# Seven of eight input tiles kept on chip through three jobs, and six output jobs moved beside the sums

## The chip, the cores and the metric

The kernel runs on all eight cores of one Trainium2 chip, without communication between them. Each core has a matrix engine (PE, with a separate weight load, PEld), a vector engine (DVE), a scalar engine (ACT), a general engine (POOL) and a queue that issues DMAs (SP); ACT and POOL issue some DMAs too. The on-chip memory has 128 partitions, PE writes into eight PSUM banks of 128 x 512 numbers. The metric is the device time of the slowest core in microseconds.

## The reference

One residual block over a sequence of 1024 tokens of 2048 features, in float32. One projection feeds eight parts; one branch is a grouped diagonal state-space scan (S5), the other chunkwise retention; both are gated, projected, merged, projected again and added to the input.

```python
h = rms_norm(x, norm_pre)
u_s, z_s, q, k, v, z_r, gl_s, gl_r = split(h @ w_in)   # 1024,1024,512,512,1024,1024,2048,2048 columns
y_s = s5_mixer(u_s, ...) * silu(z_s)                   # 64 groups of 16, state 64, scan over all tokens
y_r = retention(q, k, v) * silu(z_r)                   # 8 heads, chunks of 64, rotary q and k
m = sigmoid(gl_s) * (y_s @ w_proj_s5) + sigmoid(gl_r) * (y_r @ w_proj_ret)
x = x + rms_norm(m @ w_out, norm_post)
```

## The kernel before

Each core owns 128 tokens and computes their output alone. What its tokens need of the past (the keys, and the S5 input u) it computes itself for a window of 1024 tokens that ends with its own.

**Precision.** A float32 operand is split into a head (ACT, line 869 for x with the gain, 871 for weights) and a rest (DVE, 1142 for x, 1144 for weights); each product is three matmuls of 512 columns (`three`, lines 1472 to 1474). An entry is one 512 KB load, a pair of 128 x 512 tiles: of the weight stream ("w"), of x transposed ("x"), or of x by rows ("r"). SP loads entries in their order into `raw`, a ring of 8 (the rest is written over the raw values); heads have a ring of 5.

**Steps.** A table made by `lay_steps` lists 256 steps; every engine walks it in the same order, and PE raises `step_done` after each. The window jobs come first: k0 (keys, first half of the window), u1, u2 (u of the first half, two blocks of columns), u3, u4, k5 (second half). Each has 8 steps of 24 matmuls, and each step loads one w and one x entry; so the same x tiles of a half are loaded and split three times. In k0 and u3 the x tiles are also squared (ACT, 878) and summed (DVE, 1175) for the norm. Then come the m jobs, m0 to m3 (sums of keys times x, 4 steps each, 84 matmuls), v0 and v1 (values), and 27 own jobs, numbered 0 to 26, on the core's 128 tokens; an own step has 6 matmuls and one w entry. Own jobs 0 to 7 are spread among the others. Three of them (gates) are stored to memory by ACT and loaded back later (`SPILLED`), since their place on chip was taken.

**What hangs beside the steps.** `TURN_AT` gives eight places at which PE turns a window part that POOL has computed (`turn_window`, 16 matmuls); POOL's `window_part(j)` waits for the turn before it, and `m3_part(j)` makes another table of the same size and stores it. `scan_factors` is some 47 small POOL instructions. `STEP_IN_AT` gives eight places at which PE multiplies such a part with u (`step_inputs`, 16 matmuls), from two 512 KB loads that SP issues once the one before is used; the first of them waits until all eight m3 parts are made (`m3_ready`). ACT and DVE then copy the states. POOL scans the first half of the groups (a tree) after state part 4, and all the rest (tree, then a chain of 28 short links) after part 8; lines 730 to 735 and 547. After the scan POOL makes `lags_lo` and gates the retention output, and only then PE can run the shifts, the S5 outputs and what follows.

In the names of this text, step 103 is the step of the old table before which the eighth `step_inputs` stands; in the new table it is step 98.

## Time and profile before

| | |
|---|---|
| times of three runs | 845.6, 851.95, 853.29 us, median 851.95 |
| profiled execution: span of the slowest core (4) | 852.2 us |
| spans of all cores | 841.6 to 852.2 us; core 0: 849.2 us |
| PE, DVE, ACT, POOL busy in core 4 | 777.3, 628.5, 432.6, 446.8 us |
| read from HBM, written | 179.25 MB, 14.42 MB |

The page gives one span for the profiled execution and no time around it; the span of its slowest core lies within 0.3 us of the median of the runs. Cores 4 to 7 ran part of this execution at a lower TensorE clock, so the stages are read on core 0.

### The profile page before, as it was taken

To read this page: it belongs to the slowest core of one execution; us is meant where nothing else is said; L and a number is where in the kernel's file an instruction comes from. 1 tells how busy PE (TensorE), PEld (TensorE's weight loads), DVE (VectorE), ACT (ScalarE), POOL (GpSimd) and SP (SyncE) were. 2 spreads that over 40 slices of the span, in tenths; PEclk is the share of its full clock that TensorE was granted. 3 is DMA by queue.
4 is the path that set the end of the run, shared out by engine and by line. 5 is a ranking of instruction groups with operands and counts; after the bars stand their busy time and mean duration, and the time that the engine had idled before them with its cause. 6 is when DMAs were issued, how large, how long until landed. Compare 5 with 4: busy or idle time off the path is not lost.

```text
span 852.2 us, 9657 instructions; the slowest of 8 cores (841.6 to 852.2 us)
## 1 busy us (share of the span) xinstructions
PE 777.3 (91%) x3570; PEld 641.0 (75%) x3570; DVE 628.5 (74%) x555; ACT 432.6 (51%) x505; POOL 446.8 (52%) x455
## 2 busy tenths in 40 slices
PE   7999997999786988999998999999976999999995
PEld 5888876888565876778886888888755899876763
DVE  4677988367999778956868666997655743688985
ACT  5554432355341554455355465555673655576674
POOL 5888997379795756400029707999983100011100
PEclk7888887888786999999998999999997999999998
DMA  7648655569444999899676685888974899699994
GB/s 205 206 167 257 197 187 148 173 186 224 158 142 103 288 276 263 252 280 274 195 227 195 200 244 175 254 251 266 279 256 135 253 301 299 219 306 320 313 326 120
DMA packets 70351, 194.31 MB, mean 228 GB/s; under 512 B 23184, under 2 KB 23456, under 8 KB 69920
## 3 DMA queue, kind: packets, MB, share of 16 engines
q1 hardware_dynamic: 48672, 172.01, 65.8%
q0 software_dynamic: 3408, 12.51, 4.7%
q10 hardware_dynamic: 18224, 9.18, 4.1%
q8 instruction: 28, 0.46, 0.2%
q14 instruction: 19, 0.16, 0.1%
HBM read 179.25 MB, written 14.42 MB: 227 GB/s over the span
## 4 chain that ended last, share of the span: by engine, by line
PE 54%; DVE 15%; POOL 14%; DMA 10%; issue 4%; ACT 2%; DVEq 0%; ACTq 0%; POOLq 0%
PE psum L1472 16%; PE psum L1473 15%; PE psum L1474 15%; DMA raw<-in_wstream 7%; DVE rests L1142 6%; DVE rests L1144 5%; POOL state L735 4%; POOL scan_t L730 4%; POOL state L547 4%; POOL scan_t L731 3%; PE psum L1779 2%; PE psum L1778 2%; PE psum L1660 1%; DMA raw<-in_xT 1%; DVE square_sum L1175 1%
## 5 line engine op out<-in xcount | busy, mean ns | idle before, releaser
L1144 DVE TENSOR_TENSOR rests<-raw,heads 128x1024 fp32r<-128x1024 f32 (+1 forms) x256 | 370.7, 1470 | 112.4 <-ACT heads L871 110.1
L871 ACT ACTIVATE heads<-raw 128x1024 fp32r<-128x1024 f32 (+1 forms) x256 | 266.2, 1050 | 209.4 <-PE psum L1474 115.0
L1472 PE MATMUL psum<-heads 128*128 128x512 f32 x376 | 163.1, 434 | 29.5 <-DVE rests L1142 29.1
L1473 PE MATMUL psum<-heads,rests 128*128 128x512 f32 x376 | 160.4, 427 | 0.0
L1474 PE MATMUL psum<-rests,heads 128*128 128x512 f32 x376 | 160.2, 426 | 0.0
L1142 DVE SCALAR_TENSOR_TENSOR rests<-raw,gain_sb,heads 128x512 fp32r<-128x512 f32 x96 | 109.3, 1178 | 62.4 <-ACT squares L878 33.8
L869 ACT ACTIVATE heads<-raw,gain_sb 128x512 fp32r<-128x512 f32 x96 | 64.1, 715 | 142.8 <-issue 101.8
L1472 PEld LDWEIGHTS psum<-heads 128*128 128x128 f32 x376 | 80.2, 213 | 50.7 <-DVE rests L1142 33.5
L1472 PE MATMUL psum<-heads,xown_hi 128*128 128x512 f32 x240 | 96.1, 400 | 0.4 <-ACT gate_stage L950 0.4
L1473 PE MATMUL psum<-heads,xown_lo 128*128 128x512 f32 x240 | 94.3, 393 | 0.0
L1474 PE MATMUL psum<-rests,xown_hi 128*128 128x512 f32 x240 | 93.9, 391 | 0.0
L1474 PEld LDWEIGHTS psum<-rests,heads 128*128 128x128 f32 x376 | 80.1, 213 | 16.9
L1473 PEld LDWEIGHTS psum<-heads,rests 128*128 128x128 f32 x376 | 80.4, 214 | 15.7
L730 POOL TENSOR_TENSOR tree_t<-state,scan_re 128x448 f32<-128x448 f32 x7 | 10.7, 1533 | 83.9 <-DVE state L1251 83.5
L1474 PEld LDWEIGHTS psum<-rests,xown_hi 128*128 128x128 f32 x240 | 45.4, 189 | 9.9
L1472 PEld LDWEIGHTS psum<-heads,xown_hi 128*128 128x128 f32 x240 | 45.6, 190 | 8.9 <-ACT gate_stage L950 0.8
L1473 PEld LDWEIGHTS psum<-heads,xown_lo 128*128 128x128 f32 x240 | 45.6, 190 | 7.6
L1472 PE MATMUL psum<-kz_hi,heads 128*128 128x512 f32 x112 | 45.3, 405 | 5.0 <-DVE state L1251 4.2
L730 POOL TENSOR_TENSOR scan_t<-state,scan_re 128x64 f32<-128x64 f32 (+1 forms) x35 | 30.4, 869 | 33.1 <-DVE state L1251 30.4
L1473 PE MATMUL psum<-kz_hi,rests 128*128 128x512 f32 x112 | 44.5, 397 | 0.0
L1474 PE MATMUL psum<-kz_lo,heads 128*128 128x512 f32 x112 | 44.3, 396 | 0.0
L547 POOL TENSOR_TENSOR small<-small 128x64 f32<-128x64 f32 x56 | 31.0, 554 | 4.6
(244 smaller groups left out, 1322.2 us busy)
## 6 DMA issues: line engine op xcount, KB each, us to landing
raw<-in_wstream SPq DMA_DIRECT2D x240, 512.0 KB, 6.5
raw<-in_xT SPq DMA_DIRECT2D x48, 512.0 KB, 6.5
raw<-in_xrow SPq DMA_DIRECT2D x12, 512.0 KB, 6.9
turned<-u_stage ACTq DMA_DIRECT2D x16, 256.0 KB, 6.8
m2d<-m_stage ACTq DMA_DIRECT2D x8, 512.0 KB, 5.4
m3d<-m_stage POOLq DMA_DIRECT2D x8, 512.0 KB, 5.5
u_ring<-turned SPq DMA_DIRECT2D x8, 512.0 KB, 5.2
m_ring<-m2d SPq DMA_DIRECT2D x8, 512.0 KB, 6.6
```

The source lines that it names most:

```text
L547: then(pool.tensor_tensor(dst, a, b, op))
L730: pool.tensor_tensor(t0, state[:, src, :, groups], re, ALU.mult).then_inc(pool_step, 1)
L731: pool.tensor_tensor(t1, state[:, src, :, groups], im, ALU.mult).then_inc(pool_step, 1)
L735: add = pool.tensor_tensor(state[:, dst, :, groups], state[:, dst, :, groups], t1[:, :, ::-1, :], ALU.add)
L869: done = A.activation(dst[:, k, :], src[:, k, :], ACT.Copy, scale=gain_sb[:, f:f + 1])
L871: done = A.activation(dst[:, 0:tiles, :], src[:, 0:tiles, :], ACT.Copy)
L1142: done = V.scalar_tensor_tensor(dst[:, k, :], src[:, k, :], gain_sb[:, f:f + 1], hi[:, k, :], ALU.mult, ALU.subtract)
L1144: done = V.tensor_tensor(dst[:, 0:tiles, :], src[:, 0:tiles, :], hi[:, 0:tiles, :], ALU.subtract)
L1472: T.matmul(bank, a_hi, b_hi, start=first, stop=False)
L1473: T.matmul(bank, a_lo, b_hi, start=False, stop=False)
L1474: return T.matmul(bank, a_hi, b_lo, start=False, stop=last)
L1778: T.matmul(bank, m1[:, g].rearrange("p t h -> p (t h)"), u_own[:, g, :], start=True, stop=False)
```

## The change

Of each half's eight x tiles, seven stay on chip, split, through the half's three jobs: an x entry of tiles 0 to 6 is listed only in k0 and u3, and tile 7 in every job. That is 20 x entries instead of 48. A resident x tile has its own places for head and rest, so its raw place is free once it is split. While the tiles are resident the raw ring has 6 places and the head ring 3. `lay_rings` gives each entry the place that comes free first. Own jobs 0 to 2 stood among the steps of u4 and k5 and jobs 3 to 5 beside m1 to m3; all six stand beside m1 to m3 now, 16 own steps to each; their order and banks are new, the three gates are no longer stored and loaded back, x of the own tokens is loaded by ACT's queue and scaled by ACT and DVE instead of POOL. The turns and step inputs have new places, POOL makes its parts in strict alternation, and `scan_factors` stands between the last two m3 parts. The scratch memory of POOL's DMAs is 8192 bytes.

```diff
-OWN_JOBS = ([("gr", 0), ("gr", 1), ("gr", 2), ("zr", 0), ("zr", 1), ("zs", 0), ("q", 0), ("zs", 1), ("gr", 3)]
+OWN_JOBS = ([("zr", 0), ("gr", 0), ("zr", 1), ("gr", 1), ("zs", 0), ("gr", 2), ("q", 0), ("zs", 1), ("gr", 3)]
-EARLY_BANKS = (7, 7, 3, 3, 7, 3, 6, 7)
-SPILLED = 3
+EARLY_BANKS = (3, 2, 7, 6, 3, 2, 6, 7)
+RESIDENT = 7
...
-            add(what, job, i, ("w", W_BASE[what] + 8 * c + i, 2), ("x", 8 * half + i, 2))
-            if job == 4:
-                for n in ((), (0, 1, 2), (3, 4, 5), (6, 7), (8, 9, 10), (11, 12, 13), (14, 15), ())[i]:
-                    add_own(n // 8, n % 8)
-            if job == 5:
-                for n in ((), (0,), (1,), (2,), (3, 4), (5, 6), (7,), ())[i]:
-                    add_own(2, n)
+            x = [("x", 8 * half + i, 2)] if job % 3 == 0 or i >= RESIDENT else []
+            add(what, job, i, ("w", W_BASE[what] + 8 * c + i, 2), *x)
...
-                for own in ((0, 1), (2, 3, 4), (5, 6, 7), ())[i]:
-                    add_own(m + 2, own)
+                for own in (range(5), range(5, 11), range(11, 16), ())[i]:
+                    add_own(2 * (m - 1) + own // 8, own % 8)
...
+def tile_done(half, i):
+    return window_at(8 * (3 * half + 2) + i) + 1
+
+def lay_rings():
+    raws, raw_heads, splits = [], [], []
+    raw_free, head_free = [(0, None)] * (RAW_RING - 2) + [(tile_done(1, 2), None)] * 2, [
+        (0, None)] * (HEADS_RING - 2) + [(tile_done(1, 3), None)] * 2
+    narrow = tile_done(1, 3)
+    for e, (_, _, _, t) in enumerate(ENTRIES):
+        wide = t >= narrow + 2
+        n = RAW_RING if wide else RAW_RING - 2
+        slot = min(range(n), key=lambda r: (raw_free[r][0], r))
+        raws.append((slot, raw_free[slot][1], raw_free[slot][0]))
+        if resident(e):
+            raw_heads.append(None)
+            splits.append(splits[-1])
+        else:
+            h = min(range(HEADS_RING if wide else HEADS_RING - 2), key=lambda r: (head_free[r][0], r))
+            raw_heads.append((h, head_free[h][0]))
+            splits.append(max(head_free[h][0], splits[-1] if splits else 0))
+            head_free[h] = (t + 1, e)
+        raw_free[slot] = (splits[-1] if resident(e) else t + 1, e)
+    return raws, raw_heads, splits
...
-TURN_AT = {window_at(n): j for j, n in enumerate((21, 23, 26, 29, 34, 35, 36, 38))}
-STEP_IN_AT = {t: j for j, t in enumerate([window_at(n) for n in (44, 46)] + [nth("m", n) for n in (3, 5, 7, 9, 11, 13)])}
+TURN_AT = {window_at(n): j for j, n in enumerate((25, 27, 29, 34, 36, 38, 41, 43))}
+STEP_IN_AT = {t: j for j, t in enumerate(nth("m", n) for n in (1, 2, 3, 5, 7, 9, 11, 13))}
...
+        def wait_raw_free(engine, e):
+            prior, steps = RAWS[e][1:]
+            if prior is not None and resident(prior):
+                engine.wait_ge(rest_ready, prior + 1)
+            elif steps:
+                engine.wait_ge(step_done, steps)
...
-            for j in range(3):
+            window_part(0)
+            for j in range(1, 8):
                 window_part(j)
+                m3_part(j - 1)
             scan_factors()
-            m3_part(0)
-            window_part(3)
...
+            m3_part(7)
```

How the change moves instructions is shown at three places. First SP's queue from its start; `in_wstream` is a w entry, `in_xT` an x entry. Before:

```order
L453 DMA raw<-in_wstream 128x1024
L453 DMA raw<-in_xT 128x1024
L453 DMA raw<-in_wstream 128x1024
L453 DMA raw<-in_xT 128x1024
L453 DMA raw<-in_wstream 128x1024
L453 DMA raw<-in_xT 128x1024
L453 DMA raw<-in_wstream 128x1024
L453 DMA raw<-in_xT 128x1024
L453 DMA raw<-in_wstream 128x1024 [waits step_done]
L453 DMA raw<-in_xT 128x1024 [waits step_done]
```

And now:

```order
L501 DMA raw<-in_wstream 128x1024
L501 DMA raw<-in_xT 128x1024
L501 DMA raw<-in_wstream 128x1024 [waits rest_ready]
L501 DMA raw<-in_xT 128x1024
L501 DMA raw<-in_wstream 128x1024 [waits rest_ready]
L501 DMA raw<-in_xT 128x1024
L501 DMA raw<-in_wstream 128x1024 [waits rest_ready]
L501 DMA raw<-in_xT 128x1024
L501 DMA raw<-in_wstream 128x1024
L501 DMA raw<-in_xT 128x1024 [waits step_done]
```

Eight loads stood free at the start; now the third, the fifth and the seventh wait until the x tile before them is split, because the place that an x tile leaves is taken again while others are still unused.

The second place is SP's queue through job m1 (`in_xrow` is an entry of the m steps, `u_ring` and `m_ring` the two loads of a step input). Before:

```order
L453 DMA raw<-in_xrow 128x512 [waits step_done]
L453 DMA raw<-in_xrow 128x1024 [waits step_done]
L453 DMA raw<-in_wstream 128x1024 [waits step_done] x2
L453 DMA raw<-in_xrow 128x1024 [waits step_done]
L453 DMA raw<-in_wstream 128x1024 [waits step_done] x3
L467 DMA u_ring<-turned 128x1024 [waits u_own_taken,step_in_full]
L468 DMA m_ring<-m2d 128x1024
L453 DMA raw<-in_xrow 128x1024 [waits step_done]
L453 DMA raw<-in_wstream 128x1024 [waits step_done] x3
```

And now, from the load of m0's last step on:

```order
L501 DMA raw<-in_xrow 128x512 [waits step_done]
L501 DMA raw<-in_xrow 128x1024 [waits step_done]
L515 DMA u_ring<-turned 128x1024 [waits m3_ready,m2_stored,u_stored]
L516 DMA m_ring<-m2d 128x1024
L501 DMA raw<-in_wstream 128x1024 [waits step_done] x4
L515 DMA u_ring<-turned 128x1024 [waits u_own_taken,step_in_full]
L516 DMA m_ring<-m2d 128x1024
L501 DMA raw<-in_wstream 128x1024 [waits step_done]
L515 DMA u_ring<-turned 128x1024 [waits u_own_taken,step_in_full]
L516 DMA m_ring<-m2d 128x1024
L501 DMA raw<-in_xrow 128x1024 [waits step_done]
```

The first three step inputs, which stood in k5 and at m0's end, follow one another in m0 now, and between two m entries stand five or six w entries instead of two or three.

The third place is POOL's end of the tables, before the first tree. Before:

```order
L720 TENSOR_TENSOR m_stage<-m_stage,win_tmp 128x1024 [waits pool_step]
L722 DMA m3d<-m_stage 128x1024 [waits m3_ready]
L547 TENSOR_TENSOR m_stage<-cc_p,pow_re 128x1024 [waits m3_stored]
L547 TENSOR_TENSOR win_tmp<-cc_q,pow_im 128x1024 [waits pool_step]
L720 TENSOR_TENSOR m_stage<-m_stage,win_tmp 128x1024 [waits pool_step]
L722 DMA m3d<-m_stage 128x1024 [waits m3_ready]
```

And now:

```order
L750 COPY turner<-cc_p 128x8x16 [waits m2_full,pool_step]
L592 TENSOR_TENSOR m_stage<-cc_p,pow_re 128x1024 [waits m3_stored,window_ready]
L592 TENSOR_TENSOR win_tmp<-cc_q,pow_im 128x1024 [waits pool_step]
L765 TENSOR_TENSOR m_stage<-m_stage,win_tmp 128x1024 [waits pool_step]
L767 DMA m3d<-m_stage 128x1024 [waits m3_ready]
L706 COPY scan_re<-pow_re 64x32
L587 TENSOR_SCALAR scan_im<-pow_im 64x32 [waits pool_step]
```

Four m3 parts in a row ended the tables; now the last window part, one m3 part, the scan factors and the last m3 part do, the first of them bound to PE's turn before it.

## Rows read from the trace of the kernel before

**Rows 1.** Slowest core, first 281 us: busy PE, PEld, DVE, ACT, POOL, clock.

```profile
0.00:281.00 281.00, 253.08 (x948) 206.38 (x949) 212.85 (x177) 112.75 (x146) 217.83 (x246) 0.78 0.61 182
```

**Rows 2.** Stages of core 0: k0, u1, u2, u3, u4, k5, then m1, m2.

```profile
core 0: us, PE busy (x) PEld busy (x) DVE busy (x) ACT busy (x) POOL busy (x), PEclk, DMA share, GB/s
0.00:58.33 58.33, 51.47 (x209) 40.45 (x210) 39.17 (x45) 32.63 (x40) 43.44 (x72) 0.94 0.69 211
58.33:103.10 44.77, 43.80 (x193) 35.96 (x193) 38.26 (x51) 21.20 (x29) 39.33 (x67) 1.00 0.86 257
103.10:166.81 63.71, 51.39 (x225) 42.28 (x225) 47.15 (x30) 21.40 (x29) 58.87 (x42) 0.92 0.58 166
166.81:239.03 72.22, 59.82 (x235) 47.59 (x235) 65.10 (x37) 29.47 (x38) 62.86 (x60) 0.86 0.53 168
239.03:341.32 102.29, 79.98 (x353) 65.67 (x353) 76.79 (x55) 40.87 (x51) 57.78 (x28) 0.90 0.65 220
341.32:405.74 64.42, 59.74 (x273) 48.16 (x273) 44.85 (x42) 30.58 (x36) 7.70 (x4) 1.00 0.87 267
...
426.58:460.72 34.14, 33.80 (x164) 28.27 (x164) 24.45 (x20) 19.45 (x21) 19.66 (x13) 1.00 0.71 232
460.72:500.25 39.53, 35.38 (x164) 29.44 (x164) 28.95 (x26) 20.90 (x23) 22.53 (x16) 0.96 0.59 206
```

**Rows 3.** Waits of core 0 in total: us, times, longest us.

```profile
PE psum L1472 <- DVE rests L1142: 40.1, 16, 8.7
PE psum L1762 <- POOL y_row L833: 14.8, 1, 14.8
```

**Rows 4.** Core 0 by stage: v0 and v1, and the end of the scan.

```profile
532.69:599.65 66.96, 66.96 (x385) 58.92 (x385) 59.62 (x46) 37.33 (x39) 63.43 (x61) 1.00 0.79 251
...
630.70:665.90 35.20, 20.44 (x83) 16.61 (x83) 16.29 (x19) 13.56 (x18) 12.95 (x26) 0.81 0.52 166
```

**Rows 5.** Core 0: a window step, an own step, a turn (PE busy alone, PEclk, DMA).

```profile
63.77:69.21 5.44, 5.44 (x25) 4.50 (x25) 5.34 (x9) 3.10 (x5) 4.76 (x9) 1.00 0.69 191
...
484.85:486.21 1.36, 1.36 (x7) 1.13 (x7) 1.36 (x2) 1.06 (x1) 0.00 (x0) 1.00 0.96 383
...
280.00:290.00 10.00, 2.12 (x16) 1.00 0.77 269
```

**Rows 6.** DVE groups of core 0, 162 to 179 us: POOL on small tables.

```profile
L1142 DVE SCALAR_TENSOR_TENSOR rests<-raw,gain_sb,heads 128x512 fp32r<-128x512 f32 x6 | 4.2, 749 | 4.5 <-ACT squares L878 4.5
...
L1144 DVE TENSOR_TENSOR rests<-raw,heads 128x1024 fp32r<-128x1024 f32 x2 | 2.5, 1226 | 0.0
```

**Rows 7.** DVE groups of core 0, 186 to 215 us: POOL on parts.

```profile
L1142 DVE SCALAR_TENSOR_TENSOR rests<-raw,gain_sb,heads 128x512 fp32r<-128x512 f32 x5 | 13.7, 2778 | 0.0
L1175 DVE TENSOR_TENSOR square_sum<-square_sum,squares 128x1024 f32<-128x1024 f32 x3 | 9.5, 3164 | 0.0
L1144 DVE TENSOR_TENSOR rests<-raw,heads 128x1024 fp32r<-128x1024 f32 x3 | 8.1, 2709 | 0.0
```

**Rows 8.** DMA issues of core 0, us to landing: 18 to 60 us, then 74 to 92.

```profile
raw<-in_wstream SPq DMA_DIRECT2D x8, 512.0 KB, 3.3
raw<-in_xT SPq DMA_DIRECT2D x8, 512.0 KB, 5.1
...
raw<-in_xT SPq DMA_DIRECT2D x4, 512.0 KB, 10.8
```

**Rows 9.** ACT groups of core 0, 20 to 60 us: heads of x, squares.

```profile
L869 ACT ACTIVATE heads<-raw,gain_sb 128x512 fp32r<-128x512 f32 x14 | 9.4, 716 | 16.0 <-issue 16.0
...
L878 ACT ACTIVATE squares<-raw 128x1024 f32<-128x1024 f32 x6 | 6.3, 1043 | 0.0
```

**Rows 10.** POOL of core 0: scan factors begin, an m3 part, a window part, its end.

```profile
161.78 0.21 POOL L661 COPY scan_re<-pow_re 64x32 f32<-64x32 f32 x1
...
185.43 2.43 POOL L547 TENSOR_TENSOR m_stage<-cc_p,pow_re 128x1024 f32<-128x1024 f32 x1
...
194.58 2.04 POOL L547 TENSOR_TENSOR window<-bb_p,pow_re 128x1024 f32<-128x1024 f32 x1
...
203.14 4.47 POOL L801 TENSOR_TENSOR xown_raw<-xown_raw,gain_sb 128x2048 f32<-128x2048 f32 x1
```

**Rows 11.** DVE weight rests of core 0, 440 to 483 us, beside POOL's tree.

```profile
L1144 DVE TENSOR_TENSOR rests<-raw,heads 128x1024 fp32r<-128x1024 f32 (+1 forms) x12 | 22.3, 1905 | 11.2 <-ACT heads L871 11.0
```

More of the change, by code:

```diff
@@ L150, in after_own, with window_at, resident, raw_slot @@
     return after("own", own_job(what, c))
+def window_at(n):
+    return [t for t, s in enumerate(STEPS) if s[0] in ("k", "u")][n]
+def resident(e):
+    return ENTRIES[e][0] == "x" and ENTRIES[e][1] % 8 < RESIDENT
+def tile_done(half, i):
[20 more added lines that the diff above has]
+    return raws, raw_heads, splits
+RAWS, HEAD_AT, SPLITS = lay_rings()
+RAW_USE = [sum(r[0] == RAWS[e][0] for r in RAWS[:e + 1]) for e in range(len(ENTRIES))]
+def raw_slot(e):
+    return RAWS[e][0]
 def split_step(e):
-    return 0 if e < HEADS_RING else ENTRIES[e - HEADS_RING][3] + 1
+    return SPLITS[e]
 SQUARED = [e for e, (source, _, _, t) in enumerate(ENTRIES) if source == "x" and STEPS[t][1] in (0, 3)]
@@ L195, in build_program @@
                   b_ri, b_ir, c_ri, c_ir, d_rep, signs, eye, eye_wide, ones, dmat, zeta, xi, places_in, rope,
-                  turned, gates, m2d, m3d, out):
+                  turned, m2d, m3d, out):
     with ExitStack() as ctx:
@@ L228, in build_program @@
         xown_lo = more("xown_lo", [P, F_TILES, OWN], F32R)
+        XE = slab[0]
+        gr_row = more("gr_row", [P, D_MODEL])
         ST = slab[0]
@@ L491, in load_residual @@
                 sp.dma_start(x_res[:, :], x_rows).then_inc(res_loaded, 16)
-            tables_after = next(e for e in range(RAW_RING, len(ENTRIES)) if ENTRIES[e - RAW_RING][3] == T_OWN - 1)
             def load_constants():
@@ L1478, in entry, with x_tile, turned_before @@
                 pe.wait_ge(rest_ready, e + 1)
-                return heads[:, e % HEADS_RING], rests[:, e % RAW_RING]
+                if resident(e):
+                    i = ENTRIES[e][1] % 8
+                    return x_hi[i], x_lo[i]
+                return heads[:, HEAD_AT[e][0]], rests[:, raw_slot(e)]
+            def x_tile(t):
+                _, _, i, entries = STEPS[t]
+                return entry(entries[1]) if len(entries) > 1 else (x_hi[i], x_lo[i])
             def step_inputs_before(t):
                 return sum(at < t for at in STEP_IN_AT)
+            def turned_before(t):
+                return sum(at < t for at in TURN_AT)
             def banks_free(t):
```

181 lines of the change are left out of this document (80 added, 101 removed).

## The prediction

> **What bounds the kernel now.** I read the windows by stage first, on core 0, whose clock was full; the slowest core ran its first 281 us at a clock of 0.78 and ends only 3 us later [rows 1]. The reader is to see in them how little of a stage PE is idle or not [rows 2]. A window step is 5.44 us of PE, an own step 1.36, a turn 2.0 (its 16 matmuls span 2.12 with the pipeline's end) [rows 5], and a step input I put at 1.8, as it has 16 matmuls of 128 columns where a turn's have 144. Eight window steps are 43.5 us. So k0 (58.3, with the first loads and the norm) and u1 (44.8) are PE's own time, and m1 (34.1) too: 3.5 m steps, 8 own steps and two step inputs are 33.5; but u2 took 63.7, u3 72.2, u4 102.3 with 16 own steps and four turns (43.5 + 21.8 + 8 = 73), k5 64.4 with 8 own steps and two step inputs (43.5 + 10.9 + 3.6 = 58), m2 39.5 where m1 took 34.1. That is 20 + 25 + 29 + 6 + 5 = 85 us in which PE stood or ran at half clock.
>
> The waits say for whom: mostly DVE's split of x, 40.1 us in 16 waits [rows 3]. The groups of DVE say why: alone, a pair of x tiles costs 2 x 0.75 = 1.5 us and a weight entry 1.2 [rows 6], together 2.7 of the 5.44; beside POOL's work on the window and m3 parts the same instructions cost 2 x 2.8 = 5.6 and 2.7, and a square's addition 3.2 [rows 7], together 8.3 and in u3 11.5. From 103 us on POOL is busy nearly all the time [rows 2].
>
> The end is set elsewhere. POOL's scan starts at the eighth step input, before step 103 (at 509 us: 500.3, one m step, two own steps and a little), and PE waits for what POOL does after it [rows 3]; in that stage PE is busy 20.4 of 35.2 us [rows 4]. So the whole question is how much earlier the eighth step input comes. From there to the end it is 849 - 509 = 340 us.
>
> **The change, stage by stage, on core 0.**
>
> *k0, +15.* The matmuls are the same. But an x entry's place in the raw ring is taken again although others are free, so the second w and x entries wait for the rest of the first x, and so on in the queue, in order: x tile n + 1 is asked for when tile n is split. One round is landing, head 1.4, square 1.0 [rows 9], rest 1.5, less what the two halves of a pair overlap. A lone pair lands in 3.3 (w) and 5.1 us (x) [rows 8]. With two loads out instead of eight the first x lands at some 6.5 us, so x comes split at about 10.4, 19.7, 28.9 and 38.0 us; the fifth tile was asked for together with the fourth (42); the sixth, seventh and eighth take 7.2 each, as they are asked for ahead of their w (49, 56, 63). The last step then starts at 63 instead of 51, has its norm (1.8) and ends at 71. The gaps of 4 us may halve PE's clock now and then, as in u3, where it is 0.86 on average [rows 2]: I take 73. Bounds: 58, if the queue keeps ahead in some way that I don't see, and 83 with landings of 6.5.
>
> *u1, -1, and u2, -19.* No x is loaded but tile 7. DVE has one weight entry in 5.44 us, which even beside POOL is 2.7 [rows 7]. PE bound: 43.5, and 45 for u2, whose last step waits for tile 7.
>
> *u3, -1.* Here all eight x tiles are split and squared, as before. The first turn now stands in this stage and lets POOL go on with m3 and window parts, 9.15 and 8.6 us each (the window part with its copy) [rows 10], where it did scan factors during the first third before, beside which DVE ran undisturbed [rows 6]. DVE's work: 8 rounds of 3.9 alone or 11.5 beside POOL [rows 6, 7], with 9 us of other work. POOL has 48 to 52 us of parts to do in it (three m3, three window parts) and then waits for the fourth turn. So: 9 us of other work and 3.4 rounds inside these 50, the remaining 4 rounds at 3.9, and the last step with the norm: 71. The chain of x loads runs here too (five links), but landing plus head, square and rest (3.3 + 2.4 + 4.9 = 10.6) is no longer than DVE's round. Bounds: 60 and 80.
>
> *u4, -51, and k5, -17.* No own steps: -21.8 and -10.9. Three turns and two: 43.5 + 6 + 1 = 51; 43.5 + 4 = 47.5. POOL paces the turns by one m3 and one window part, 17.7 us [rows 10], while they stand 2 to 3 steps and a turn apart (13 to 18 us), and POOL starts them one ahead: no wait of PE.
>
> *m0, +11.* 3.5 steps, 19.0 us, and now three step inputs (5.4) instead of one. The first waits for the last m3 part. After the fourth turn POOL needs three pairs (53), an m3 part (9), the scan factors (185.4 - 161.8 = 23.6 [rows 10]) and an m3 part: some 92 us beside a busy DVE and 80 beside an idle one. PE needs 90 to get there. Then come the two loads, 5 us and more [rows 8]. I take a wait of 4. The next two step inputs are one step of 5.4 apart, but each needs the one before used, then two landings of about 5 to 7: 1.5 each. 31.5 in all. Bounds 24 and 42.
>
> *m1, +12; m2, +13; m3 up to the eighth step input, +4.* Ten or eleven own steps more in m1 and 8 in m2 are 8 x 1.36 = 10.9 each; m1 then is 44.4 and 2 for loads. Demand on the DMA rises from 232 GB/s [rows 2] to 12.3 MB in 44.4 us = 277 (19.5 entries and four step input loads of 0.52 MB), which v0 and v1 with 251 at a share of 0.79 and PE without a gap [rows 4] come near to. In m2 stands PE's wait for the states behind DVE's backlog beside POOL's tree, 5 before (39.5 - 34.1), 8 now. Beside the tree a weight rest costs 1.9 [rows 11]: 20 entries are 38 us, with states and sums, which I put at 10, 48 against 44 of PE: just about level. Before step 98 stand one m step, five own steps: 13.2 instead of 8.9. Bounds: -6 for all of it if the backlog is no longer than before, +27 with the first rival below.
>
> *Behind it, +3.* The scan starts with more own steps beside it, and PE arrives 5 x 1.36 = 6.8 us later, out of its 14.8 of waiting [rows 3]: still POOL's. POOL's last links lose a little of the time in which DVE stood: 3 at most. The gates' store and load (0.8 MB each way) go from where nothing waited for them: nothing.
>
> The sum: 15 - 1 - 19 - 1 - 51 - 17 + 11 + 12 + 13 + 4 = -34 before the scan and +3 in it: -31. The step input comes at 475 instead of 509, the profiled execution's 852.2 becomes 821, and its span and the median of the runs (851.95) are the same number here: **821 us**.
>
> **A rule weighed.** The Trainium skill, page "DMA: Bandwidth & Descriptors", section "Rules for kernel authors", says to issue a DMA early and wait for it late, so that its fixed cost overlaps; the new queue start does the opposite. Its fit in "Anatomy of one DMA", 2.0 us and the bytes over 436 GB/s, gives an estimate of 3.2 us for an entry, and the row of 3.3 agrees; k0 would come out the same by it.
>
> **Rivals.** *DVE bounds m1 to m3, 840 us.* If a weight rest beside the tree has to wait for the whole of one POOL instruction and costs 2.7, as beside the parts [rows 7],, then 20 entries are 54 us and with 10 for states and sums 64, against 52 in my sum, in two of the jobs, less what lies ahead in the ring: +19. For it: own steps follow each other at 1.36 and DVE has no slack in them [rows 5]. Against: 1.9 measured [rows 11]. The Trainium skill, page "SBUF — State Buffer", section "Who interferes with whom", says that a vector instruction with two inputs in the on-chip memory is blocked for the whole of a GpSimd instruction that reads it; by that rule this rival comes out, and rows 7 agree with it, rows 11 only in part.
>
> *The chains of x loads cost little, 803 us.* If k0 stays at 60 (tiles asked for early enough) and u3 at 65 (POOL parks at a turn and DVE sprints), 13 and 6 come off. For it: DVE is fast again whenever POOL waits for a turn [rows 6]. Against: the order of the queue, which leaves no other reading.
>
> *The lower clock shows, 855 us.* A die at 0.8 for 281 us, as in the slowest core [rows 1], lost nothing before, as PE stood anyway; u1, u2 and the first 48 us of u4 are PE bound now and lie in that time, 136 us, and a quarter of that is 34. It would end where the kernel was.
>
> *Slower: x loads land late, 880 us.* One mechanism: each of the ten links in k0 and u3 contains a landing. If these are like those at 74 to 92 us, 10.8 us [rows 8], where POOL's loads shared the engines, k0's links cost 6 more each and u3's exceed DVE's round by 6: 5 x 6 + 5 x 6 = 60. It decides from landings of about 8 us, where the gain is gone. Against it: 3.3 to 5.1 in k0 [rows 8], and those loads of POOL come after it.
>
> **Chances and range.** Forecast 0.46 (811 to 832), DVE bound 0.18 (832 to 849), chains cheap 0.18 (797 to 811), lower clock 0.1, slower 0.08. What a measurement of this kernel can tell from no change is about 1%, 8.5 us. Faster by more: forecast, cheap chains and nearly all of the DVE case, 0.80; within 1%: 0.12; slower 0.08. The range of 8 in 10 takes in the bounds of k0, u3 and the m jobs: 799 to 847.
>
> **What would show it.** Right: k0 ends at 70 to 76 us with PE waiting for x rests in its first steps and SP waiting for `rest_ready`; u1 and u2 at 44 to 46 us; u3 still near 70, DVE without a gap in it; u4 and k5 without waits; a wait of some us at the first step input; m1 and m2 at 45 to 53; 340 to 345 us from the eighth step input to the end. Wrong: a m1 or m2 of over 60, or PE waiting for weight entries' loads in them; a u3 of under 60; a first step input that waits over 12 us for POOL.

## The result, and the profile after

The changed kernel takes **862.3 us** (median of 4 runs, 860.1 to 863.6) against 852.6 for the kernel before on the same chip. The ratio is 1.0127, with a 95% interval from 1.0074 to 1.0181: 1.3% slower, a small change but clear of noise, where I forecast 821 us and a range of 799 to 847. In some executions of these kernels the cores of one die show a lower granted clock throughout and the time is longer; the intervals leave such executions out, and three of run three's four timings below and four of run four's five are of that kind, so the ratios of these two are rough. The profiled execution took 861.8 us in core 3, the slowest. The cores have become unequal, where they stood within 11 us of each other; they are 29 us apart now:

```profile
core 0: 855.5 us, clock 0.939
core 1: 832.7 us, clock 0.953
...
core 3: 861.8 us, clock 0.921
```

**The stages.** These are the windows of core 0 that answer to [rows 2]: k0, u1, u2, u3, u4, k5, then m1 and m2.

```profile
core 0: us, PE busy (x) PEld busy (x) DVE busy (x) ACT busy (x) POOL busy (x), PEclk, DMA share, GB/s
0.00:84.30 84.30, 59.92 (x209) 43.97 (x210) 38.16 (x42) 30.76 (x37) 68.91 (x140) 0.86 0.50 158
84.30:140.20 55.90, 46.29 (x193) 37.78 (x192) 46.21 (x37) 11.98 (x15) 45.21 (x23) 0.91 0.25 85
140.20:183.70 43.50, 43.50 (x194) 36.03 (x193) 17.06 (x14) 11.89 (x13) 0.00 (x0) 1.00 0.43 133
183.70:262.10 78.40, 61.13 (x252) 50.03 (x251) 64.41 (x42) 28.11 (x37) 50.15 (x24) 0.83 0.49 161
262.10:311.70 49.60, 49.60 (x241) 41.94 (x241) 21.58 (x17) 12.96 (x16) 34.93 (x19) 1.00 0.52 170
311.70:367.80 56.10, 50.62 (x225) 42.50 (x224) 29.07 (x33) 18.34 (x32) 43.90 (x62) 0.94 0.58 177
```

```profile
403.40:448.30 44.90, 44.65 (x212) 37.28 (x212) 37.48 (x27) 28.94 (x30) 24.86 (x14) 1.00 0.81 273
448.30:500.60 52.30, 46.64 (x212) 38.76 (x212) 39.71 (x35) 31.42 (x34) 22.80 (x15) 0.93 0.70 238
```

Beside what the prediction said, in us of core 0 (the last row runs from the end of m2 to the eighth step input; the last column is the best kernel found, run six below):

| | before | forecast | after | miss | run six |
|---|---|---|---|---|---|
| k0 | 58.3 | 73 | 84.3 | +11.3 | 57.7 |
| u1 | 44.8 | 43.5 | 55.9 | +12.4 | 43.5 |
| u2 | 63.7 | 45 | 43.5 | -1.5 | 44.7 |
| u3 | 72.2 | 71 | 78.4 | +7.4 | 68.5 |
| u4 | 102.3 | 51 | 49.6 | -1.4 | 49.6 |
| k5 | 64.4 | 47.5 | 56.1 | +8.6 | 47.6 |
| m0 | 20.8 | 31.5 | 35.6 | +4.1 | 37.3 |
| m1 | 34.1 | 46.4 | 44.9 | -1.5 | 44.5 |
| m2 | 39.5 | 52.4 | 52.3 | 0 | 52.9 |
| to the 8th step input | 8.9 | 13.2 | 16.1 | +2.9 | 15.6 |

The eighth step input comes at 516.7 us, 8 later than before and 42 later than forecast; from there to the end it is 855.5 - 516.7 = 339 us, against 340 before and 343 forecast. So the whole miss lies ahead of it. u2, u4, m1 and m2 came out as worked; the loss is in single steps of k0, u1, u3, k5 and m0.

The two largest of these, in k0 and u1, stand in four of the eight cores only. In cores 0, 3, 5 and 7 k0 took 82 to 84 us and u1 53 to 56; in cores 1, 2, 4 and 6 k0 took 70 to 72, where the sum had 71 ahead of its allowance for the clock, and u1 44 to 45. Core 1, at 832.7 us, is inside the forecast's range. The metric is the slowest core, and that is one of the other four.

The sum of PE's waits for x's rests (`rests` for tile 7, `x_lo` for the resident ones) has indeed fallen, from 40.1 us to 33.0, as the waits of core 0 up to 368 us show beside [rows 3] (us, times, longest in us). What took its place is seen here too: a turn that waits for DVE's take of a u job, and POOL, which stands 70.6 us for the first turn:

```profile
POOL turner L750 <- PE psum L1703: 95.2, 3, 70.6
...
PE psum L1514 <- DVE rests L1185: 20.6, 3, 9.6
...
PE psum L1514 <- DVE x_lo L1185: 12.4, 4, 6.1
...
PE psum L1703 <- DVE u_stage L1273: 8.4, 1, 8.4
```

**The last step of k0.** POOL asks for four loads of 0.5 MB at 57.4 to 59.6 us; the last x tile of the first half is asked for at 60.2, when the sixth link of the queue's chain is through:

```profile
57.41 0.65 POOL L824 DMA_DIRECT2D bb_p<-in_b_ri  x1 [0.30 <-POOL small L587]
...
60.15 0.33 SPq L501 DMA_DIRECT2D raw<-in_xT  x1
```

These four loads come 14 us sooner than in the kernel before, where the first was asked for at 71.2 (67 to 71 in the eight cores, and 57 to 60 now). The transfers issued at 57 to 66 us in core 0 (KB each, median us to landing), then those of core 1 at 40 to 58.5, whose last x tile left at 55.8, ahead of POOL's:

```profile
cc_q<-in_c_ir POOLq DMA_DIRECT2D x1, 512.0 KB, 14.6
raw<-in_xT SPq DMA_DIRECT2D x1, 512.0 KB, 9.9
```

```profile
raw<-in_xT SPq DMA_DIRECT2D x3, 512.0 KB, 3.2
```

The eight cores divide at this place. In 0, 3, 5 and 7 the last x tile was asked for at 58.9 to 60.2, behind POOL's first load, and landed in 8.1 to 9.9 us; in 1, 2, 4 and 6 at 54.8 to 56.5, ahead of it, and landed in 3.2 to 3.6.

PE then stood for 8.4 us in core 0 and went on at half clock: a 128x512 matmul is listed with 0.63 us, where it has 0.39 at full clock. Steps follow each other at 5.44; this one took 18.3.

```profile
74.39 0.76 PE L1514 MATMUL psum<-heads 128*128 128x512 f32 x1 [8.39 <-DVE rests L1185]
...
74.96 0.63 PE L1515 MATMUL psum<-heads,rests 128*128 128x512 f32 x1
```

**The last step of u1.** DVE's work on k (`k_zeta`, `kz_lo`) is done in u1. In core 0 it starts 13 us later than in core 1, as k0 ended later, and so stands beside POOL's wide instructions on the parameters. These too come sooner than in the kernel before, at 88.7 us where they began at 108.8:

```profile
108.78 2.86 POOL L676 TENSOR_SCALAR cc_p<-cc_p,sign_sb 128x1024 f32<-128x1024 f32 x1
```

Now:

```profile
88.70 2.85 POOL L721 TENSOR_SCALAR cc_p<-cc_p,sign_sb 128x1024 f32<-128x1024 f32 x1
91.65 4.08 POOL L722 TENSOR_SCALAR bb_q<-bb_q,sign_sb 128x1024 f32<-128x1024 f32 x1
```

Beside the first two of them, which read one table each, DVE keeps its pace: `k_zeta` takes 0.69 us. From 95.8 on POOL multiplies two tables at a time, and the same instruction takes 2.77. The rests of the last x tile then take 5.24 for the pair, not 1.5, and PE waits 9.6 us:

```profile
95.13 0.69 DVE L1254 TENSOR_TENSOR k_zeta<-k_rot,rz 128x512 f32<-128x512 f32 x1
...
120.19 2.77 DVE L1254 TENSOR_TENSOR k_zeta<-k_rot,rz 128x512 f32<-128x512 f32 x1
...
126.56 5.24 DVE L1185 SCALAR_TENSOR_TENSOR rests<-raw,gain_sb,heads 128x512 fp32r<-128x512 f32 x2
```

**u3, k5 and m0.** The second step of u3 begins with a turn. It writes the banks that u2 has just filled, and DVE comes to `u_stage`, its take of the u job out of the banks (3.8 us), behind two x entries and two weight entries, so PE stands 8.4 us and does the turn at half clock: 4.18 us for 16 matmuls instead of 2.12. The same in k5: 5.5 us, and 4.18 again. The row of k5 names no engine, but DVE's `u_stage` runs from 318.65 to 322.49 there, and the turn starts at 322.58.

```profile
197.53 4.18 PE L1703 MATMUL psum<-turner,window 128*128 128x144 f32 x16 [8.37 <-DVE u_stage L1273]
...
322.58 4.18 PE L1703 MATMUL psum<-turner,window 128*128 128x144 f32 x16 [5.48 <-issue]
```

In m0 the first step input waits for 1.1 us only, but the second, one step behind it, for 7.6: its load is asked for at 384.13, when DVE has copied the first `u_ring` (383.84), behind the work on k of k5.

```profile
389.51 2.90 PE L1725 MATMUL psum<-u_ring,m_ring 128*128 128x128 f32 x12 [7.64 <-DMA m_ring<-m2d]
```

At the scan's end PE waits for POOL as before, 11.8 us instead of 14.8 [rows 3].

```profile
PE psum L1804 <- POOL y_row L866: 11.8, 1, 11.8
```

### The profile page after: what moved, and what is told of

It reads as the page before. It is cut to its first block, busy times and chain, and to the rows that moved or that the text cites. A ratio compares the mean times of both kernels' runs of the same rounds, so it can differ in the third digit from the quotient of the medians.

```text
span 861.8 us, 9487 instructions; the slowest of 8 cores (832.7 to 861.8 us)
## 1 busy us (share of the span) xinstructions
PE 773.8 (90%) x3570; PEld 642.2 (75%) x3570; DVE 570.5 (66%) x514; ACT 408.3 (47%) x469; POOL 426.9 (50%) x453
## 4 chain that ended last, share of the span: by engine, by line
PE 50%; POOL 15%; DVE 15%; DMA 8%; issue 7%; ACT 3%; SPq 0%; DVEq 0%; POOLq 0%; ACTq 0%
PE psum L1514 14%; PE psum L1516 13%; PE psum L1515 13%; DMA raw<-in_xT 5%; DVE rests L1187 5%; POOL state L780 4%; POOL scan_t L776 4%; POOL scan_t L775 4%; POOL state L592 3%; DVE x_lo L1185 2%; DMA raw<-in_wstream 2%; PE psum L1703 2%; PE psum L1821 2%; PE psum L1820 2%; PE psum L1725 1%
## 5 line engine op out<-in xcount | busy, mean ns | idle before, releaser
L1187 DVE TENSOR_TENSOR rests<-raw,heads 128x1024 fp32r<-128x1024 f32 x256 | 359.5, 1428 | 199.2 <-ACT heads L910 198.2
L910 ACT ACTIVATE heads<-raw 128x1024 fp32r<-128x1024 f32 x256 | 266.1, 1051 | 303.9 <-PE psum L1516 234.6
L1514 PE MATMUL psum<-x_hi,heads 128*128 128x512 f32 x224 | 87.9, 392 | 0.0
L1516 PE MATMUL psum<-x_lo,heads 128*128 128x512 f32 x224 | 87.2, 389 | 0.0
L1515 PE MATMUL psum<-x_hi,rests 128*128 128x512 f32 x224 | 87.2, 389 | 0.0
L1514 PE MATMUL psum<-heads,x_hi 128*128 128x512 f32 x104 | 43.2, 416 | 9.9 <-DVE x_lo L1185 9.9
L1515 PEld LDWEIGHTS psum<-x_hi,rests 128*128 128x128 f32 x224 | 42.1, 188 | 8.6
L1514 PEld LDWEIGHTS psum<-x_hi,heads 128*128 128x128 f32 x224 | 42.1, 188 | 8.5
L1516 PE MATMUL psum<-kz_lo,heads 128*128 128x512 f32 x112 | 47.5, 424 | 0.0
L1515 PE MATMUL psum<-heads,x_lo 128*128 128x512 f32 x104 | 42.3, 407 | 0.0
L1516 PE MATMUL psum<-rests,x_hi 128*128 128x512 f32 x104 | 42.3, 406 | 0.0
```

Of the source, the lines that this page charges most:

```text
L910: done = A.activation(dst[:, 0:tiles, :], src[:, 0:tiles, :], ACT.Copy)
L1187: done = V.tensor_tensor(dst[:, 0:tiles, :], src[:, 0:tiles, :], hi[:, 0:tiles, :], ALU.subtract)
L1514: T.matmul(bank, a_hi, b_hi, start=first, stop=False)
L1515: T.matmul(bank, a_lo, b_hi, start=False, stop=False)
L1516: return T.matmul(bank, a_hi, b_lo, start=False, stop=last)
```

## The experiments

Each run stands beside the kernel before on its own chip, and "before" is that median; the changed kernel itself was not timed on these chips, so runs are compared with it by their ratios, and its own is 1.013. A ratio without an interval had none.

| run | edit | us | before | ratio (95%) |
|---|---|---|---|---|
| one | POOL's loads later | 860.0 | 858.2 | 1.003 (0.998 to 1.007) |
| two | oldest free raw place | 835.4 | 858.2 | 0.977 (0.971 to 0.983) |
| three | turns a step later | 856.1 | 858.2 | 0.998 |
| four | three turns in u2 | 863.8 | 858.2 | 1.007 |
| five | POOL's wide work behind u1 | 857.3 | 853.6 | 1.004 (1.001 to 1.007) |
| six | two and three | 814.3 | 853.6 | 0.953 (0.947 to 0.960) |
| seven | two, turns in u2 | 854.5 | 853.6 | 1.001 (0.998 to 1.003) |
| eight | two, step inputs spread | 829.8 | 853.6 | 0.972 (0.964 to 0.981) |
| nine | six, scan factors early | 816.6 | 853.1 | 0.956 (0.951 to 0.961) |
| ten | nine, step inputs spread | 813.6 | 853.1 | 0.956 (0.951 to 0.961) |
| eleven | two, first turn in u2 | 820.8 | 849.8 | 0.965 (0.959 to 0.970) |
| twelve | eleven, step inputs spread | 817.2 | 849.8 | 0.960 (0.956 to 0.965) |
| thirteen | u3 without POOL | 843.8 | 848.6 | one timing |

**Run one: the four loads out of the way.**

```diff
-            for dst, src in ((bb_p, b_ri), (bb_q, b_ir), (cc_p, c_ri), (cc_q, c_ir)):
-                pool.dma_start(...).then_inc(params_loaded, 16)
             swap_quadrants()
             sign_quadrants()
             first_powers()
+            for dst, src in ((bb_p, b_ri), (bb_q, b_ir), (cc_p, c_ri), (cc_q, c_ir)):
+                pool.dma_start(...).then_inc(params_loaded, 16)
```

> The changed kernel, with POOL's four loads of the S5 parameters asked for some 12 us later (behind the quadrants and first powers, near 70 us instead of 57 to 61). Theory L (late landing): in cores 0, 3, 5 and 7 the load of the last x tile of the first half is asked for at 60.2, behind these four, and lands in 9.9 us instead of 3.1 to 3.4; PE then stands and runs at half clock, 11 to 13 us are lost in the last step of k0, and POOL's wide instructions meet DVE's k work in u1, 10 to 12.7 us more in its last step. With the loads out of the way k0 ends at 71 to 77 on all cores, the last step of u1 loses about 1 us everywhere, and the slowest core ends near 841 us. Rival (DVE is what is late in these cores): k0 ends at 77, but u1 still loses 10 us or more, 855. Rival (the loads have nothing to do with it): 862.

k0 ended at 70 to 78 us in all cores, and its last step took 3 to 5.6 us more than a step's 5.44 (the norm's 1.8 among them) instead of up to 12.9, so the late landing is shown. But u1's last step still lost 7.6 to 9.8 us in cores 0, 2, 4 and 7, those whose k0 ended at 75 or later: the first rival, DVE late, holds for u1. The ratio fell by 1.0 point, from 1.013 to 1.003.

**Run two: the queue's chain taken out.**

```diff
-        slot = min(range(n), key=lambda r: (raw_free[r][0], r))
+        slot = min(range(n), key=lambda r: (raw_free[r][0], -1 if raw_free[r][1] is None else raw_free[r][1], r))
```

> The changed kernel, with one difference in the laying out of the raw ring: among places that come free at the same step the one never used, then the one used longest ago, is taken, and not the lowest number. The first six entries are then asked for at once, and the second x tile doesn't wait for the rest of the first. Theory Q (the queue's own chain makes k0 long): no stall in steps 1 to 3 (5 to 18 us together now) and k0 ends at 58 to 63 us as in the kernel before; POOL's parameter loads find nothing in their way, so the last steps of k0 and u1 lose under 5 and 2 us: 862 less 22 to 25 is about 838. Rival (ACT and DVE pace k0, two x splits apart): steps 1 to 3 still lose over 8 us, k0 ends at 68 or more, 850.

Theory Q holds: k0 57 to 60 us, u1 43.5 in all cores, and the time is 835.4 for the 838 expected. Six loads leave at once. POOL's four loads are back at 66 to 71 us and its wide instructions at 98 to 101, so it was the chain that had let POOL run ahead. SP's issues of the changed kernel, then of this one:

```profile
11.11 0.33 SPq L501 DMA_DIRECT2D raw<-in_wstream  x1
11.48 0.43 SPq L501 DMA_DIRECT2D raw<-in_xT  x1
21.12 0.33 SPq L501 DMA_DIRECT2D raw<-in_wstream  x1
```

```profile
1.64 0.42 SPq L501 DMA_DIRECT2D raw<-in_wstream  x1
2.10 0.65 SPq L501 DMA_DIRECT2D raw<-in_xT  x1
2.79 0.64 SPq L501 DMA_DIRECT2D raw<-in_wstream  x1
3.48 0.55 SPq L501 DMA_DIRECT2D raw<-in_xT  x1
```

So the one tie-break in `lay_rings` (which place is taken among those that come free at the same step) cost 3.6 points of the ratio. In core 0 it is worth 38 us up to the end of u1: the 15 that I had in the sum, and the two misses of 11 and 12 that follow from k0's late end. u3 stayed at 79: the chain is not what makes it long.

**Run three: the turns out of the second steps.**

```diff
-TURN_AT = {... enumerate((25, 27, 29, 34, 36, 38, 41, 43))}
+TURN_AT = {... enumerate((26, 28, 30, 34, 36, 38, 42, 44))}
```

> The changed kernel, with its turns at window steps 26, 28, 30, 34, 36, 38, 42, 44 instead of 25, 27, 29, 34, 36, 38, 41, 43. Theory T (a turn in the second step of a job waits in PE's order for DVE to take the u job before out of the banks): the stalls of 10.8 us in step 25 and 8.5 in step 41 go, nothing else grows by more than 3 us: 862 less 16 is 846. Rival (DVE's backlog is the same wherever the turn stands): the time comes back as stalls at the next x tile or in the last step of u3, where 12.8 us are lost now, and only the 8 us of k5 are saved: 855. Second rival: POOL's last m3 part comes later, and the first step input of m0 takes it back: 860.

In core 0 u3 fell from 78.4 to 68.4 and k5 from 56.1 to 47.6, as theory T has it, 18.5 us, and the eighth step input came 20 us sooner (496.5 for 516.5). The first step input now waited 1.3 to 5.4 us in the eight cores where it had waited 1.1, and the second less for it. Four of the cores still had the stalls of k0 and u1, and one of them was the slowest. Of the 20 us core 0's span kept 7.5: from the eighth step input to its end it took 351.5 us for 339. Why is not shown. The last 101 us ran at a granted clock of 0.85, where the changed kernel had 0.97, but in run one they had 0.87, and the same part took 343.

**Run four: turns in u2, with the old queue.**

```diff
+TURN_AT = {... enumerate((18, 20, 22, 26, 30, 34, 38, 43))}
```

> The changed kernel, with three of its turns in u2, where DVE splits only weights (window steps 18, 20, 22, 26, 30, 34, 38, 43). POOL waited 70.6 us for the first turn, so its parts can be done there. Theory P (u3 is long because POOL's parts stand beside DVE's split of x): the turn's wait for DVE in step 25 goes, the stalls of u3 fall from 29 us to 12 or less, u2 grows by its three turns, 6 us, k5 loses its stall of 8.5: 862 less 6 to 25 us, about 840. Rival (u3's stalls are DVE's own work and the half clock after each gap): u3 stays at 70 us or more and the time at 853.

The rival is nearer than theory P: u3 took 83.6 us in core 0 (75 to 84 in all), with 18.7 us in which ACT waited for x loads, and u2 grew by 6 to 8 us. k5 did lose its stall (45.5). As the chain of loads still stood in this run, it doesn't say what POOL's parts cost in u3; run thirteen does. The time, 863.8, is no gain.

**Run five: POOL's wide work held back.**

```diff
+            pool.wait_ge(step_done, window_at(15) + 1)
+            for dst, src in ((bb_p, b_ri), (bb_q, b_ir), (cc_p, c_ri), (cc_q, c_ir)):
+                pool.dma_start(...).then_inc(params_loaded, 16)
             scale_inputs()
```

> The changed kernel, with POOL's loads of the S5 parameters and its eight wide instructions on them (128x1024, at 88 to 111 us, with the first two window parts behind them) held back until u1 is done. POOL waited 70.6 us for its first turn, so this waits for nobody. With the loads alone out of the way (run before) the last step of k0 fell from 18.3 to 9 to 11 us, but the last step of u1 still lost 8 to 10 us in cores 0, 2, 4 and 7. Theory W (in the cores whose k0 ends after 75 us DVE's k work meets POOL's wide instructions and DVE is late for the last tile of u1): u1 takes 43.5 to 45 us in all eight cores, T = 862 less 9 to 12 of k0 and 10 to 12 of u1 in the slowest, 840. Rival (DVE's k work alone, or the clock after a gap, is what is late): u1 still takes 50 us or more in some cores, and the time is 853 to 860 as with the loads alone.

u1 took 43.5 us in all eight cores: theory W holds, its stall was DVE beside POOL's wide instructions. k0 still ended at 76 to 77 us in four cores, so a late k0 alone does not make it. But the time, 857, is in the rival's range for another reason: u3 rose from 78 to 83 us to 84 to 91, as POOL now ran into it. That POOL was idle for 70 us didn't mean that its work could stand anywhere. The windows of u1 and u3 in core 1:

```profile
76.50:120.00 43.50, 43.50 (x193) 36.02 (x193) 26.48 (x37) 12.33 (x15) 11.68 (x16) 1.00 0.34 109
163.70:253.50 89.80, 64.16 (x251) 52.52 (x252) 73.39 (x43) 28.01 (x37) 63.09 (x30) 0.79 0.45 141
```

**Run six: two and three together.**

> Both edits at once: the oldest free place in the raw ring, and the turns at 26, 28, 30, 34, 36, 38, 42, 44. Alone they gave 835.4 and 856 against 862 for the changed kernel. Theory T (the waits of 9 to 13 us in the second steps of u3 and k5 are of the turns' place and owe nothing to the x loads): u3 69 instead of 79, k5 47.6 instead of 56, and the stalls at the first two step inputs stay at 10 to 12 together: 835 less 14 to 18 is 819. Rival (the end is bound elsewhere by then, as run three saved 18 us up to k5 in core 0 and only 7.5 of its span, its last 350 us at a lower granted clock): 829.

814.3, better than theory T's 819, and 4.7% under the kernel before. Here are u3 and k5 of core 0. What is left in m0 is a wait of 4.6 to 6.8 us at the first step input: in core 0 SP asks for its loads at 315.2, when POOL has made the last m3 part.

```profile
145.90:214.40 68.50, 56.45 (x252) 47.12 (x251) 63.03 (x39) 27.90 (x37) 46.80 (x23) 0.90 0.65 184
264.00:311.60 47.60, 47.60 (x225) 39.97 (x225) 30.98 (x35) 18.23 (x32) 42.75 (x60) 1.00 0.68 193
```

**Run seven: turns in u2, with the new queue** (18, 20, 22, 30, 34, 38, 42, 44).

> The oldest free place, and three turns in u2, one at the end of u3 (18, 20, 22, 30, 34, 38, 42, 44), so that POOL's parts fill u2 and reach only some 16 us into u3. With turns in u2 alone u3 still took 80 us: ACT waited 18.7 us for x loads there, as the queue went one x tile at a time. Theory P+Q (u3 needs both: POOL away from DVE's splits, and loads that are not chained): u3 falls to 55 to 60, u2 takes 50, k5 47.6: about 811. Rival (u3's floor is DVE's own work with the half clock after each gap): u3 stays at 68 or more, 822 or above.

A miss of my own making: with k0 at 58 us u2 begins at 101, before POOL has its first window part (132 us), so PE stood 20.0 us at the first turn and u2 took 72. u3 was 67 to 74 with fewer parts in it; neither theory got its test.

```profile
PE psum L1703 <- POOL turner L750: 20.0, 1, 20.0
```

**Run eight: step inputs spread.**

```diff
-STEP_IN_AT = {... (1, 2, 3, 5, 7, 9, 11, 13))}
+STEP_IN_AT = {... (1, 3, 5, 6, 7, 9, 11, 13))}
```

> The oldest free place, and the second to fifth step inputs at m steps 3, 5, 6, 7 instead of 2, 3, 5, 7 (the eighth stays before the fourteenth). Theory S (the second step input, one m step behind the first, waits in PE's order for two loads that SP asks for only when DVE has copied the first, behind its k work: 6.4 to 12.5 us): the 8 to 12 us of step 50 fall to under 3 and nothing else grows: 835 less 6 to 9 is 827. Rival (DVE's k work is late by as much whatever PE waits for, and the time comes back at the first own job or at the start of m2): 834.

Theory S holds in part: PE's wait at the second step input fell from 4.5 to 9.6 us in run two to 1.7 to 6.4, and the time is 829.8 after 835.4, where 827 was expected and 834 by the rival; the ratios' intervals overlap.

**Run nine: the scan factors while POOL waits.**

```diff
             window_part(0)
+            scan_factors()
             for j in range(1, 8):
                 window_part(j)
                 m3_part(j - 1)
-            scan_factors()
             m3_part(7)
```

> Run six (oldest free place, turns a step later; 814.3) with POOL's scan factors done behind its first window part, where it waits 23 us for the first turn, and no longer between its last two m3 parts. Theory R (the last m3 part, at 315 us in core 0, is late by the scan factors' 22 us, and that is the 7 to 9.4 us for which PE stands at the first step input): the stall of step 49 goes, the second step input then loses 6 to 9 us as in the changed kernel, so that together some 3 to 5 are saved: 810. Rival (POOL's chain has slack and the step input waits for its two loads only): 814.

The stall of the first step input went, as theory R has it, and PE waited 5.0 to 8.3 us at the second in its stead; but u3 rose from 68.5 to 70 to 75, since the second window part now fell into it. Net nothing: 816.6.

**Run ten: all four.**

> Run nine with the second to fifth step inputs at m steps 3, 5, 6, 7 as in run eight (which saved 5.6 us there). Theories R and S together: neither the first nor the second step input waits, m0 takes 28 instead of 35 to 37 us: 814 less 8 to 11 is 804. Rival (DVE's k work stands in both, and one wait takes the place of the other): 810.

m0 took 23 to 27 us instead of 35 to 37, with one step input of 1.8 fewer in it, and the time is 813.6: the 804 was not reached. u3's 72 to 75 took 5 of the gain, and from the eighth step input on it is 343 to 354 us.

**Runs eleven and twelve: the first turn in the last step of u2** (23, 27, 30, 34, 36, 38, 42, 44), without and with the spread step inputs.

> The oldest free place and the turns at 23, 27, 30, 34, 36, 38, 42, 44: run six with the first turn in the last step of u2, where POOL is ready for it since some 142 us and DVE has long taken u1 (in run six it came at 161.5 and waited 4.7 us for DVE). u3 has two turns instead of three. Theory M (u3 is what is left of three things: turns that wait for DVE's take, PE at half clock after each gap, DVE beside POOL; and POOL's chain from the first turn on sets the first step input): the stalls of 6 to 8 us in step 26 and 7 to 9 in step 49 go, POOL stands beside u3 as long as before: u3 62 us instead of 68.5, 814 less 10 is 804. Rival (what is given to one stage is taken back in the other, as with the scan factors moved in run nine): 812 to 817.

> Run eleven with the second to fifth step inputs at m steps 3, 5, 6, 7. By theory M and S the second step input would lose 7 to 9 us again in run eleven, as the first no longer waits, and doesn't here: 798. Rival (as in run ten, where all waits of m0 were gone and the time stayed at 813.6): 811.

Theory M fell. u3 took 74 to 75 us; PE stood most in its sixth step (5.8 us in core 0) and its last (4.4), and it still waited 4 to 7 us at the first step input in both runs. 820.8 and 817.2: the rival, that a stage takes back what another is given, is nearer.

**Run thirteen: u3 alone.** Run two, with all turns behind u3 and POOL made to wait for its end.

```diff
+TURN_AT = {... enumerate((34, 35, 37, 39, 42, 44, 46, 47))}
...
+            pool.wait_ge(step_done, window_at(31) + 1)
             for j in range(1, 8):
                 window_part(j)
```

> To read u3 alone, not for its total: the oldest free place, all eight turns behind u3 (34, 35, 37, 39, 42, 44, 46, 47), and POOL made to wait for the end of u3 before its second window part, so that in u3 no turn stands and POOL does nothing. Theory D (u3's excess over 43.5 us is DVE's splits, squares and take beside POOL, and the gaps and half clock they lead to): u3 takes 45 to 49 us, and x rests and square sums take 1.4 and 1.2 us throughout. Rival C (the queue and the order of DVE's work keep u3 long even when DVE runs undisturbed): 55 us or more. The time up to the first step input is lost to POOL's chain, which starts 40 us later than in run six: total 840 to 870.

Theory D holds: **47.8 us** in core 0, 46.5 to 52.1 in all, against 78.4 with the very same splits, squares and take (79.0 in run two, which has the same queue). The edit takes both POOL and the three turns out of u3, and its 31 us are what the two cost together. Run six tells them apart roughly: with the turns a step later u3 is 68.5, and less their 6 us of work still 15 above run thirteen, for DVE beside POOL and the waits that are left. The window of u3 here, and DVE's groups in it:

```profile
144.30:192.20 47.90, 45.93 (x204) 37.19 (x203) 35.30 (x34) 24.90 (x31) 0.00 (x0) 1.00 0.71 198
...
L1219 DVE TENSOR_TENSOR square_sum<-square_sum,squares 128x1024 f32<-128x1024 f32 x7 | 8.6, 1223 | 0.0
L1186 DVE SCALAR_TENSOR_TENSOR x_lo<-raw,gain_sb,x_hi 128x512 fp32r<-128x512 f32 x12 | 8.5, 754 | 6.7 <-ACT squares L918 4.2 <-issue 2.6
```

and the same groups in the changed kernel's u3, where DVE is busy 64.4 us and not 35.3:

```profile
L1185 DVE SCALAR_TENSOR_TENSOR x_lo<-raw,gain_sb,x_hi 128x512 fp32r<-128x512 f32 x12 | 18.0, 1541 | 4.1 <-ACT squares L917 2.5 <-issue 1.6
...
L1218 DVE TENSOR_TENSOR square_sum<-square_sum,squares 128x1024 f32<-128x1024 f32 x7 | 15.3, 2186 | 0.0
```

The Trainium skill, page "SBUF — State Buffer", section "Who interferes with whom", says that a vector instruction with two inputs in the on-chip memory contends with a GpSimd instruction that reads it, and that the shared port is held for a whole instruction. These two groups agree: they take 0.754 and 1.223 us with POOL idle, and single ones up to 2.9 and 3.6 with it at work. The rows of u1 above do not: `k_zeta` has two such inputs and took 0.69 us at 95.13, inside POOL's one-table instruction of 91.65, which reads that memory too. In all eight cores most of DVE's instructions of this kind kept their pace inside these two of POOL, a few took up to 0.8 us more, and POOL's own took 2.85 to 4.27 us. So the rule fits POOL's two-table instructions here, and not its one-table ones.

POOL's parts must of course be done somewhere: here PE waited for them in k5 and m0, which took 70 and 59 us, and the time was 843.8.

## Why the prediction was wrong

**The frame held.** The end is the eighth step input and a constant behind it (343 forecast, 339 measured), the own jobs cost m1 and m2 what 1.36 us a step gives (44.9 and 52.3 for 46.4 and 52.4), u2 and u4 run at PE's own pace, and k0 is lengthened by the chain of x loads. What the kernel pays for moving the own jobs and step inputs, from the end of k5 to the eighth step input, rose from 103 to 149 us, where I had 143.5. (The prediction's text has ten or eleven own steps more in m1; its sum took 8, and so it is: 212 matmuls in the window for 164.)

**k0, +11: the step that failed is "the sixth, seventh and eighth take 7.2 each".** The eighth took 14.2, from its issue at 60.15 to PE's start at 74.39: its load had the landing of my slower rival (9.9 us, where the sum had 3.3 to 5.1), once, because it was asked for behind POOL's four loads. I had set that rival aside with "those loads of POOL come after it". That took POOL's times from the kernel before, and they moved as well: with POOL's loads at 71.2 the issue at 60.2 would still have been ahead of them. They came at 57.4, since POOL's own first load landed 5 us sooner with two loads out instead of eight, and POOL went from there to these loads in 49.6 us instead of 58.5. DVE was busy 29 of the first 71 us beside it, and 51 before; that this is what made POOL quicker is likely but not shown. Run one shows the late landing, and run two the chain as the root of both. The half clock behind the wait cost a further 2.7 us.

**u1, +12: the step that failed is "PE bound: 43.5".** I counted one weight entry for DVE and forgot its work on k, which stands in u1 and goes from 0.69 to 2.77 us an instruction beside POOL's wide instructions on two tables. In the kernel before this work ran from 62.5 to 94 us in core 0, and those instructions began at 108.8; now it ran from 87.9 to 126.6, and they began at 88.7. The one came 25 us later and the other 20 sooner. Run five shows it by taking POOL away. The two stalls are one cause: both are gone in all cores with the place of x chosen otherwise (run two). Of its 38 us in core 0 the eighth step input kept 34 and the core's span 26.

**u3, +7, and k5, +9: "lets POOL go on" and "no wait of PE" failed.** I priced a turn at 2 us and asked whether POOL is ready for it; the wait was for DVE, which has to take the u job before out of the banks that the turn writes. It lost 10.8 us in u3's second step and 8.5 in k5's, clock included, and runs three and six take both out (u3 68.5, k5 47.6). That DVE beside POOL is what else makes u3 long was right. Run thirteen has 30.6 us of u3's 78.4 for POOL and turns together, of which the three turns' work is 6, and 10.8 more are what the first of them lost by its wait.

**m0, +4:** I put the wait on the first step input (4) and 1.5 on each of the next; the first waited 1.1, the second 7.6, for a load that SP asks for only when DVE is through its work on k (run eight). POOL's chain ahead of the first adds up to 95 us from the prediction's own terms, not 92; it was done in time all the same.

**The rivals.** DVE as the bound of m1 and m2 didn't come: m1 lies 1.5 us under the sum and m2 on it. The lower clock did not show as a whole die at 0.78, but in pieces, behind each wait. The slower rival was right in its mechanism at one link of ten, and too dear: what made the kernel slower is four waits of 5 to 10 us with the half clock behind them, in k0, u1, u3 and k5, which I had taken as nothing. In k0 and u1 work of two engines met that had stood apart, and in u3 and k5 a turn was put right behind the take that it needs.

**Still open:** how u3 falls between 68 and 91 us with the places of turns and parts, for which my numbers failed in runs four, nine and eleven; and why the part behind the eighth step input takes 341 to 354 us in the quicker kernels, for 339 in core 0 of the changed one. The granted clock does not tell: in the last 100 us of core 0 it was 0.82 in run two and 0.98 in run six, and the part took 347 and 349. Whether x kept on chip without the moved own jobs would be better was not tried.

## What to carry to other kernels

When a change makes a stage longer, write down what every other engine does at the new time, its loads too, and ask whether that engine moves as well: PE's stalls came from POOL's four loads and wide instructions, which the same chain of waits had let run 14 and 20 us ahead of their old times in core 0. A place in a ring that was just given up is the worst one to take again, as its release is the latest; take the oldest. And when an instruction is put at the head of a stage, ask which engine has to free what it writes, not only which one feeds it.

## What the runs showed of the hardware

A wait costs more than its length. The granted clock was 0.50, 1.2 of 2.4 GHz, when PE went on after waits of 8.4, 9.6 and 5.5 us, as these windows of the changed kernel's core 0 show, and the matmuls of 512 columns behind them were mostly listed with 0.63 us (the first 0.76 and 0.80) instead of 0.39; the step with a wait of 8.4 took 18.3 us, where 5.44, the norm's 1.8 and the wait make 15.6.

```profile
74.40:77.00 2.60, 2.60 (x6) 2.11 (x7) 2.56 (x3) 2.02 (x2) 2.36 (x4) 0.50 0.50 203
132.00:137.00 5.00, 5.00 (x12) 3.94 (x13) 0.94 (x1) 0.00 (x0) 0.00 (x0) 0.50 0.00 0
322.60:328.00 5.40, 5.40 (x20) 5.11 (x21) 1.60 (x2) 1.08 (x2) 1.46 (x3) 0.50 0.86 194
```

The load of the last x tile landed in 3.2 to 3.6 us in the four cores in which it left ahead of POOL's four of 0.5 MB, and in 8.1 to 9.9 behind them; the last of POOL's took 14.6 in core 0. The Trainium skill, page "DMA: Bandwidth & Descriptors", section "Anatomy of one DMA", has a fit of 2.0 us and the bytes over 436 GB/s, made for transfers that GpSimd issues; carried over to such an entry, which SP issues, it gives an estimate of 3.2 us, and the trace agrees for the load that left ahead only.
